# Storing the scaled rows ahead of three expert weight loads, and a final sum in half rows that runs one row tile ahead

## What was changed

Between the dense and the expert stage, SyncE loads the third unit of expert 0 once the last product by w_o is done, and the fourth unit and the two down units only when all four stores to vbuf have landed. The first gather's index list is copied by VectorE, right after it has made slots. VectorE's first two low parts stand behind a semaphore that GpSimd raises after it has issued the first gather, and behind the arguments of the router's exponentials; ScalarE makes the fourth high part behind a square root. In the final sum every load and store is cut into a left and a right half of 1024 columns, each pair of left halves has a semaphore of its own, and VectorE adds the left halves of tile q + 1 before it scales tile q.

```diff
             for i in range(2):
                 load_g(0, i)
-            sp.wait_ge(res_done, NOB)
-            for i in range(2, 4):
-                load_g(0, i)
+            sp.wait_ge(unit_used, n_wo + NOB * NOU)
+            load_g(0, 2)
+            sp.wait_ge(v_out, 16 * NOB)
+            load_g(0, 3)
             for k in range(2):
                 load_d(0, k)
...
+            halves = (slice(0, D // 2), slice(D // 2, D))
             for q in range(Q):
-                for k in range(2):
-                    sp.dma_start(yk[:, q, k, :], ybuf_v[k, :, q, :]).then_inc(yk_in[q], 16)
+                for h, c in enumerate(halves):
+                    for k in range(2):
+                        sp.dma_start(yk[:, q, k, c], ybuf_v[k, :, q, c]).then_inc(yk_in[q][h], 16)
             for q in range(Q):
-                sp.wait_ge(f_out, 2 * q + 2)
                 dst = ...
-                sp.dma_start(dst, yk[:, q, 0, :]).then_inc(f_st, 16)
+                for h, c in enumerate(halves):
+                    sp.wait_ge(f_out, 2 * q + h + 1)
+                    sp.dma_start(dst[:, c], yk[:, q, 0, c]).then_inc(f_st, 16)
...
             act.wait_ge(res_done, NOB)
-            for i in range(4):
+            for i in range(3):
                 mhi_(0, i)
             act.wait_ge(h_rs, 1)
             act.activation(stat[0:TQ, 2, 0:Q], stat[0:TQ, 1, 0:Q], ACT.Sqrt).then_inc(a_in_, 1)
+            mhi_(0, 3)
...
             for q in range(Q):
-                pe.wait_ge(yk_in[q], 32)
+                pe.wait_ge(yk_in[q][1], 32)
...
                                      scalar=-1.0, in1=efar[0:C, :], op0=ALU.add, op1=ALU.add).then_inc(sl_done, 1)
+            dve.wait_ge(sl_done, 1)
+            dve.tensor_copy(idg[0:C, :], slots[0:C, 0, 0:1]).then_inc(ix_done, 1)
...
-            for i in range(2):
-                mlo_(0, i)
             dve.wait_ge(a_in_, QX + 1)
...
             TT(r(2), r(2), stat[t, 3, 0:Q], ALU.mult).then_inc(r_arg, 1)
+            dve.wait_ge(g0_out, 1)
+            for i in range(2):
+                mlo_(0, i)
             dve.wait_ge(r_exp, 2)
...
-            for q in range(Q):
+            def left_sum(q):
+                y = yk[0:TQ, q, 0, :]
+                dve.wait_ge(yk_in[q][0], 32)
+                fc(TT(y[:, lh], y[:, lh], htok[0:TQ, q, lh], ALU.add))
+                TT(y[:, lh], y[:, lh], yk[0:TQ, q, 1, lh], ALU.add).then_inc(f_sum, 1)
+
+            def scaled(q):
                 c = slice(q, q + 1)
                 y = yk[0:TQ, q, 0, :]
-                dve.wait_ge(yk_in[q], 32)
-                fc(TT(y[:, lh], y[:, lh], htok[0:TQ, q, lh], ALU.add))
-                TT(y[:, lh], y[:, lh], yk[0:TQ, q, 1, lh], ALU.add).then_inc(f_sum, 1)
                 dve.wait_ge(f_ss, 2 * q + 2)
...
+            left_sum(0)
+            for q in range(1, Q):
+                left_sum(q)
+                scaled(q - 1)
+            scaled(Q - 1)
...
             def gather_e(e):
-                ge(pool, xg_in, e * 16)
-                pool.tensor_copy(idg[0:C, :], slots[0:C, e, 0:1]).then_inc(ix_done, 1)
+                if not isinstance(e, int) or e:
+                    pool.wait_ge(xg_in, e * 16)
+                    pool.tensor_copy(idg[0:C, :], slots[0:C, e, 0:1]).then_inc(ix_done, 1)
...
             gather_e(0)
+            pool.nop().then_inc(g0_out, 1)
             gather_e(1)
```

More of the change, by code:

```diff
@@ L326, in build @@
         cst = sem("cst")
+        g0_out = sem("g0_out")
         es_done, pos_done = sem("es_done"), sem("pos_done")
@@ L346, in build @@
         osl_in = sem("osl_in")
-        yk_in = [sem(f"yk_in{q}") for q in range(Q)]
+        yk_in = [[sem(f"yk_in{q}_{h}") for h in range(2)] for q in range(Q)]
         fn_in = sem("fn_in")
@@ L351, in build @@
         f_nrm = sem("f_nrm")
-        one_in = sem("one_in")
         f_sum, f_pe = sem("f_sum"), sem("f_pe")
@@ L566, in _ @@
             sp.nop()
+            halves = (slice(0, D // 2), slice(D // 2, D))
             for q in range(Q):
-                for k in range(2):
-                    sp.dma_start(yk[:, q, k, :], ybuf_v[k, :, q, :]).then_inc(yk_in[q], 16)
+                for h, c in enumerate(halves):
+                    for k in range(2):
+                        sp.dma_start(yk[:, q, k, c], ybuf_v[k, :, q, c]).then_inc(yk_in[q][h], 16)
             for q in range(Q):
-                sp.wait_ge(f_out, 2 * q + 2)
                 dst = y_sample.rearrange("b j d -> (b j) d") if q == Q - 1 else y_prompt[0][q * TQ:(q + 1) * TQ, :]
-                sp.dma_start(dst, yk[:, q, 0, :]).then_inc(f_st, 16)
-            sp.wait_ge(f_st, 16 * Q)
+                for h, c in enumerate(halves):
+                    sp.wait_ge(f_out, 2 * q + h + 1)
+                    sp.dma_start(dst[:, c], yk[:, q, 0, c]).then_inc(f_st, 16)
+            sp.wait_ge(f_st, 16 * 2 * Q)
             sp.wait_ge(out_in, 16 * 10)
@@ L623, in gelu_act @@
                 act.activation(gt[:, :], gt[:, :], ACT.Sigmoid, scale=1.5957691216057308).then_inc(ysg, 1)
-            act.wait_ge(one_in, 1)
-            act.activation(stat[:, 7, 0:1], stat[:, 7, 1:2], ACT.Sqrt).then_inc(f_nrm, 1)
+            act.wait_ge(f_nrm, 1)
+            act.activation(stat[:, 7, 0:1], stat[:, 7, 1:2], ACT.Sqrt)
             def root(i):
@@ L1408, in newton @@
                 return TT(y, y, w, ALU.mult)
-            dve.memset(stat[:, 7, 1:2], 1.0).then_inc(one_in, 1)
+            dve.memset(stat[:, 7, 1:2], 1.0).then_inc(f_nrm, 1)
             own = Own(dve, d_in)
```

## What the kernel has to compute

```python
h = h + merged @ w_o
h = h + hier_moe(rmsnorm(h, norm2), ...)     # 32 experts, top-2 within one group of 8
return rmsnorm(h, final_norm)

# hier_moe, per token t:
pg, gi = top_k(softmax(t @ w_coarse), 1)     # one expert group of four
vals, ei = top_k((t @ w_fine)[group gi], 2)  # two experts of it
act = silu(t @ w_gate[e]) * (t @ w_up[e]) * gate(t, e)
out += act @ w_down[e]
```

## Baseline

| what | value |
|---|---|
| median of 3 runs | 1583.95 us (1583.47 to 1584.68) |
| the profiled execution's own time | 1584.01 us |
| its span in the trace | 1582.1 us |
| busy: PE, DVE, ACT, POOL | 93%, 60%, 43%, 27% of the span |
| DMA, slices 26 to 38 of 40 (989 to 1503 us) | 363 to 385 GB/s |
| store of scaled rows (vbuf<-xt), x4 | 768 KB each, median 3.5 us from issue to landing |
| read of the results (yk<-ybuf), x6 | 1024 KB each, median 9.9 us |
| store of the output (out<-yk), x3 | 1024 KB each, median 3.9 us |

### Its profile

The page is one execution under the profiler, slowest core; times in us unless marked ns, Lnnn a source line. Parts: engine busy times, 40 slices in busy tenths (PEclk is TensorE's granted clock), DMA queues, the critical chain, the costliest instruction groups (busy, mean ns, idle before and its releaser), DMA issues.

```text
span 1582.1 us, 20135 instructions
## 1 busy us (share of the span) xinstructions
PE 1470.3 (93%) x7310; PEld 1155.8 (73%) x7310; DVE 951.2 (60%) x1231; ACT 679.3 (43%) x660; POOL 424.4 (27%) x560
## 2 busy tenths in 40 slices
PE   5999999999999999999999976999999898999993
PEld 4999899989999999999978864545544454454541
DVE  7779768899486343333444437665666666566524
ACT  6323322332322232222322254766666666666631
POOL 1399999939910000000000002111111111111100
PEclk9999999999999999999999986999999999999996
DMA  8334333333434346334344436999999999999955
GB/s 227 102 103 133 107 103 111 109 106 110 131 109 131 124 124 221 119 120 133 126 140 153 175 150 224 363 382 385 378 371 384 380 368 367 372 369 378 367 190 239
DMA packets 167231, 343.50 MB, mean 217 GB/s; under 512 B 25442, under 2 KB 112674, under 8 KB 155256
## 3 DMA queue, kind: packets, MB, share of 16 engines
q1 hardware_dynamic: 154672, 321.80, 58.4%
q0 software_dynamic: 5632, 15.96, 2.7%
q10 hardware_dynamic: 6872, 4.99, 1.0%
HBM read 336.89 MB, written 20.50 MB: 226 GB/s over the span
## 4 chain that ended last, share of the span: by engine, by line
PE 54%; DMA 26%; DVE 13%; ACT 5%; issue 2%; SPq 0%; POOL 0%; DVEq 0%; ACTq 0%; POOLq 0%
PE PS L1001 37%; DMA mraw_b<-w_up 23%; PE PS L1121 8%; DVE mLg L1820 4%; ACT mHg L811 4%; DVE spL L1317 2%; PE PS L1229 2%; PE PS L1209 1%; PE PS L981 1%; PE PS L1018 1%; DMA vbuf<-xt 1%; PE PS L960 1%; DMA xt<-x_sample 1%; PE PS L1030 1%; DVE tmp L1655 0%
## 5 line engine op out<-in xcount | busy, mean ns | idle before, releaser
L1001 PE MATMUL PS<-uHL,spH 128*128 128x384 f32 (+1 forms) x1984 | 517.4, 342 | 1.7 <-ACT tmp L735 1.0
L1317 DVE TENSOR_TENSOR spL<-raw,spH 128x2048 fp32r<-128x2048 f32 x100 | 236.9, 2369 | 270.9 <-ACT spH L601 269.6
L1001 PEld LDWEIGHTS PS<-uHL,spH 128*128 128x128 f32 x1984 | 360.1, 188 | 16.6 <-issue 14.5
L601 ACT ACTIVATE spH<-raw 128x2048 fp32r<-128x2048 f32 x100 | 191.4, 1914 | 392.8 <-PE PS L1001 297.5
L1001 PE MATMUL PS<-uHL,spL 128*128 128x384 f32 (+1 forms) x992 | 336.8, 340 | 0.0
L1209 PE MATMUL PS<-mHg,xT 128*128 128x512 f32 x512 | 212.8, 416 | 38.3 <-DVE mLg L1820 38.2
L1229 PE MATMUL PS<-mraw_b,aT 128*68 128x512 f32 x512 | 226.6, 596 | 2.0 <-ACT aT L824 2.0
L1820 DVE TENSOR_TENSOR mLg<-mraw_b,mHg 128x2048 fp32r<-128x2048 f32 x64 | 146.3, 2291 | 136.5 <-ACT mHg L811 136.5
L1209 PE MATMUL PS<-mLg,xT 128*64 128x512 f32 x512 | 207.4, 405 | 0.0
L1001 PEld LDWEIGHTS PS<-uHL,spL 128*128 128x128 f32 x992 | 187.3, 189 | 0.0
L1820 DVE TENSOR_TENSOR mLg<-mraw_a,mHg 128x2048 fp32r<-128x2048 f32 x64 | 143.9, 2288 | 62.2 <-ACT mHg L811 61.7
(11 more groups left out here) (329 smaller groups left out, 1655.8 us busy)
## 6 DMA issues: line engine op xcount, KB each, us to landing
raw<-w_in SPq DMA_DIRECT2D x64, 1024.0 KB, 5.8
mraw_b<-w_down SPq DMA_DIRECT2D x64, 1024.0 KB, 11.9
mraw_a<-w_gate SPq DMA_DIRECT2D x32, 1024.0 KB, 12.2
mraw_a<-w_up SPq DMA_DIRECT2D x32, 1024.0 KB, 12.7
mraw_b<-w_gate SPq DMA_DIRECT2D x32, 1024.0 KB, 13.3
mraw_b<-w_up SPq DMA_DIRECT2D x32, 1024.0 KB, 13.4
raw<-w_o SPq DMA_DIRECT2D x16, 1024.0 KB, 5.0
raw<-w_conv_out SPq DMA_DIRECT2D x8, 1024.0 KB, 5.5
```

What stands on the lines that cost most here:

```text
L601: act.activation(spH[:, s, :], raw[:, s, :], ACT.Copy).then_inc(hi_done, 1)
L1001: ins = pe.matmul(PS[:, b + m, 0:rhs.shape[3]], PT[w][:, s, k * UW + m * P:k * UW + (m + 1) * P], rhs[:, a, k0 + k, :], start=first and k ...
L1317: dve.tensor_tensor(spL[:, s, :], raw[:, s, :], spH[:, s, :].bitcast(F32), ALU.subtract).then_inc(lo_done, 1)
```

## Timing with the edit

The kernel now needs 0.65% less time.

The changed kernel takes 1573.76 us, median of 4 runs (1571.08 to 1574.19), against 1584.03 us for the kernel before (4 runs). The ratio is 0.9935, with a 95% interval of 0.9921 to 0.9949: faster by 0.65%, or about 10.3 us. The profiled execution took 1574.06 us, its span in the trace is 1571.9 us.

A forecast was written before the change was run, and what follows sets the result against it. TensorE was taken to bound the dense stage, DMA the expert stage, chains of small steps the boundary and final sum. 1583.95 - 4.0 (boundary) - 5.7 (final sum) = 1574.3 us, range 1571.5 to 1579.5.

The forecast's parts named there:

- The boundary: Between dense and expert stage: the last vbuf store lands near 942, so slots becomes the last condition; expert 0 starts 4.0 earlier.
- The index list: At the stage boundary: VectorE's copy of it ends near 948.8 instead of 952.97.
- the steps that were said to move along with the earlier start: At expert 0's start: sums for the router, the low parts and the gate product move with the 4.0.
- the store and the index copy: Before the first gather: the store releases GpSimd only at 951.1, then the index copy takes 1.81.
- The weight stream: Expert stage: the DMA has room at 960 to 970 (share 0.33), so the full stream should begin 4.0 earlier.
- The rival: Expert 1's first two units wait 2.3 us longer, the stream starts some 8 us later: 1586 us; slower given 0.04.
- The final sum: End of kernel: summing a tile ahead hides squares and tile 1's left sums, 1.2 + 1.2 + 2.5 = 4.9; 5.7 in all.
- the last store: End of the final sum: a half-row last store takes about 0.8 less.

## Afterwards

### Why the prediction was right

The forecast was 1574.3 us (1571.5 to 1579.5), the changed kernel took 1573.76. The main cause of the 10.3 us is two shortened chains of about equal weight, at the two places where a chain of small steps bounds the kernel: the start of the first expert and the final sum. With the final sum changed alone the kernel took 1579.58 us (ratio 0.9972), with the boundary changed alone 1578.86 us (ratio 0.9965); the two savings, about 4.4 and 5.5, add up to the whole.

**The boundary was said to save 4.0.** It saved 5.1 from the list of rows (slots) to the first gate product of expert 0: 15.27 before, 10.17 after, and 10.17 again with the boundary changed alone. The direction and the chain were right: the first gather waited for a store that shared the DMA with four weight units, and with three of them held back the store landed in 3.5 instead of 12.9. The index list was ready 4.26 earlier, as forecast. What the forecast left out is behind it. The gather reached TensorE 4.25 after its work began instead of 5.85, 1.60 less; but of that 0.64 was lost again, mostly because the first gate product stands behind the product of the router's gates, and VectorE, which now makes its low parts first, finished those gates 0.57 after TensorE was free. So the steps that were said to move along with the earlier start did so only in part. Why the gather got shorter is not settled: in the three runs where two weight units of expert 1 were issued ahead of it (before: 950.76 and 952.96 against 954.03) it took 5.70 to 5.85, in four others, where they followed it (after: 951.70 against 949.07), 4.15 to 4.61. With VectorE's order alone changed it took 8.02, but there its own work took 3.01 and the first unit was issued during it. The link is read from the issue times and was not tested by itself.

**The forecast counted the store and the index copy as one sum, and that hid how they depend on each other.** The gather had two chains of conditions with the same end: the store, which landed at 951.0 and had the index copy behind it, and GpSimd's index copy itself, which did not get on while VectorE made its two long low parts (the 128x2048 differences mraw minus mHg, 948.46 to 952.93). With the load order alone changed, the store landed by 941.6, the copy started at 948.71, right behind slots, and still ended at 953.04 after 4.33; the kernel took 1584.4 us (ratio 0.9998). With VectorE's order alone changed, the list was there at 949.68 and the gather waited for the store; 1584.81 us (ratio 1.0002). Only both together shorten the chain. And of VectorE's part it is the low parts behind the gather that count: with both parts in place and the copy put back on GpSimd, the copy took 0.21 and the kernel 1579.07 us (ratio 0.9969), no different from the copy on VectorE within the noise. The old row gave the hint, a copy of 52 values at 1.81 (951.16 to 952.97) where the same copy takes 0.18 for the second expert (959.90); the forecast took it as the price of the copy. Because the change did both parts at once, the sum came out all the same.

The Trainium skill says in the GPSIMD Engine Reference, section Key points, that GpSimd shares its SBUF interfaces with VectorE and that VectorE instructions with two SBUF inputs are among those that contend. The low parts are such instructions (mraw minus mHg), and the traces agree, with 4.33 against 0.21 for the same copy, which ended 0.06 behind the second low part; VectorE's short statistics beside the copy did it no harm.

**The weight stream was said to follow the earlier start.** It did: the first weight unit in the chain of waits came at 1009.02 instead of 1015.71, the DMA share at 960 to 970 rose from 0.33 to 0.62, and from the first product to the first read of the results the expert stage took 579.46 against 579.05. The rival, that expert 1's first units would be issued 2.3 later and the stream would start late, had its premise right and its end wrong: they were issued 1.8 later measured from slots (3.98 instead of 2.22), but the next two wait for VectorE's third and fourth low parts, which start 0.25 behind the first product of expert 0, and that came 5.1 earlier; the third unit was issued at 960.45 instead of 966.36.

**The final sum was said to save 4.9 in its chain and 0.8 at the last store.** From tile 0's first statistic to the end of the last scaling it took 14.39 instead of 19.41, 5.02 less, and with the final sum changed alone 14.41. The last half row was out 3.18 after the scaling, where the whole row took 4.31, 1.13 less. Squares of two tiles (1.2 each) and the left sums of one (2.5) were hidden, as counted. The whole final sum, from the first read on, took 34.55 instead of 39.24, 4.7 less and not 5.7, for the reason that follows.

**A term was left out.** The forecast put the cut of the reads into halves at nothing. It cost 1.56: TensorE's first sum of tile 0 started 8.89 after the first read instead of 7.33. With the reads in whole rows again it started after 7.36, though that kernel was not faster (1574.71 us). TensorE adds the right halves, which are read behind the left ones; VectorE's left halves were there after 6.40, sooner than the whole rows (7.38). Reading the right halves first was not tried. The DMA view of the final stretch shows what happens, first of the kernel before (40 slices of 1.05 us from 1540), then after (40 slices of 0.925 us from 1535), GB/s:

```profile
GB/s 180 101 0 70 234 421 406 437 429 437 429 421 429 414 437 429 398 421 187 0 0 0 374 382 242 0 0 0 0 250 374 375 0 0 0 0 125 382 460 31
```

```profile
GB/s 177 53 0 62 270 292 244 235 372 412 399 345 354 425 421 412 416 416 407 421 416 407 84 0 35 412 399 288 0 0 0 97 394 412 230 0 381 394 359 0
```

The reads begin in the fourth slice of each row. Whole rows reach over 400 GB/s two slices later (421); half rows run at 235 to 292 for four slices. The Trainium skill, in DMA: Bandwidth & Descriptors, section Bandwidth, advises transfers of at least 1 MiB for at least 75% of peak, beside a table of transfers issued from GpSimd; these reads are issued by SyncE, and smaller pieces are slower for the first of them only, for half rows of 512 KB reach 407 to 425 later. The left-out 1.56 nearly cancels against the 1.1 that the boundary gave on top and 0.8 of scatter in code that the change doesn't touch. So it is luck that the total is closer (0.5) than its terms; the two mechanisms are not.

### What to carry to other kernels

When a wait ends, look at what else ends at that moment. Two conditions with the same end each show no gain when removed alone and the whole gain when removed together, so try both before an idea is thrown away. A tiny instruction with ten times its usual duration may be a wait inside the instruction, as here; find what the neighbouring engine runs in the same stretch. And in a chain at the end of a kernel that no engine fills, start the next tile's independent work before the current tile's wait: here the stretch fell from 19.41 to 14.39.

### What the runs showed of the hardware that was not expected

- GpSimd's copy of 52 values took 0.21 beside VectorE's short instructions and 4.33 beside two low parts of 128x2048 that ran back to back (948.51 to 952.98); it didn't finish in between. In the changed kernel the next two copies also began during a low part, took 0.58 (953.34) and 0.78 (961.88), and ended 0.05 behind its end.
- A semaphore raised by an instruction behind the indirect DMA on GpSimd came before that DMA's recorded work: with VectorE's order alone changed, VectorE's low parts started 0.23 ahead of it, and its 1.08 became 3.01. Unlike the copy it got through before the second low part ended (956.21 against 957.46). In the runs where VectorE had short work left and started its low parts 0.11 (950.39 against 950.50) or 0.30 (951.83 against 952.13) behind, it stayed at 1.08. In these runs the order that the semaphore seems to give hung on a few tenths of a microsecond.
- Half rows as reads started at 235 to 292 GB/s where whole rows started at over 400, though the pieces were issued 0.55 apart (6.57 for 12), which at 512 KB each would be about 950 GB/s, far more than the DMA moved. Why is open.
